# A decoder layer's first normalization: x squared by whole columns, three modulation rows on TensorE

### What is the reference?

```python
c_act = jax.nn.silu(c)                       # c: (1, 1024)
mod = c_act @ w_mod[l] + b_mod[l]            # w_mod: (1024, 9 * 1024)
sh1, sc1, g1, sh2, sc2, g2, sh3, sc3, g3 = jnp.split(mod, N_MOD, axis=-1)
h = modulate(rms_norm(x, norm_ffn1[l]), sh1, sc1)      # x: (1, 1024, 1024)
x = x + FFN_RES_WEIGHT * g1[:, None, :] * swiglu(h, ffn1_gate[l], ffn1_up[l], ffn1_down[l])   # D_FF = 2816
...
def rms_norm(x, g):
    xf = x.astype(jnp.float32)
    y = xf * lax.rsqrt(jnp.mean(xf * xf, axis=-1, keepdims=True) + EPS)
    return (y * g.astype(jnp.float32)).astype(x.dtype)
def modulate(h, shift, scale):
    return h * (1 + scale[:, None, :]) + shift[:, None, :]
def swiglu(h, w_gate, w_up, w_down):
    return (jax.nn.silu(h @ w_gate) * (h @ w_up)) @ w_down
```

### Which lines change?

x is laid out in memory column by column, and one transfer brings a whole column (512 KB) instead of two halves of columns. Squares are taken and added by whole columns (the last one by halves): column 0 squared by VectorE, the others by ScalarE. Both halves' sums over the partitions come after all the columns, as four matmuls of 128x128 against ones for each half. The rows 1, 2 and 3 of the modulation are summed by TensorE, from a transposed layout of these rows, into PSUM; the others stay on VectorE. In each pair the scale comes ahead of the shift. Column 0 is scaled and shifted by halves, straight from PSUM; columns 1 to 7 as whole tiles of 1024. The products of the second pair of chunks no longer stay two columns behind. The chunks 4 and 5 (down) are split right after the last column, no longer between the first inner tiles.

```diff
-EARLY_MODS = [n for c in range(KC) for n in (2 * c, 2 * c + 1)] + list(range(GATE_AT, REST_AT))
+EARLY_MODS = [n for c in range(KC) for n in (2 * c + 1, 2 * c)] + list(range(GATE_AT, REST_AT))
+PE_ROWS = (1, 2, 3)
+ROW_BANK = {1: 6, 2: 2, 3: 3}
+ROW_COLS = HALF // KC
 LATE_MODS = list(range(REST_AT, MODC))
 EARLY_SLOTS = 8
 LATE_PER_STEP = 6
-FIRST_LAG = 2
-WARM_C, WARM_SPREAD = 7, 2
+WARM_C, WARM_TOTAL = 8, 1
 P_SLOTS = 3
-NORM_AT = [0, 2 * KC]
+NORM_AT = [0, KC + 1]
 LAT_AT = 2 * KC
 STD_AT = [0, 2]
 LAT_STD_AT = 4
 GAINS_AT = MODC
 LAT_GAIN_AT = MODC + 3 * KC
 PREV_MASK_AT = LAT_GAIN_AT + 3
-SMALL = PREV_MASK_AT + 1
+C_AT = PREV_MASK_AT + 1
...
-        extra_hi = [sb(f"extra{n}_hi", [P, D], F32R, t_at + at_kb * KB) for n, at_kb in ((3, 40), (5, 32))]
-        extra_lo = [sb(f"extra{n}_lo", [P, D], F32R, t_at + at_kb * KB) for n, at_kb in ((3, 44), (5, 36))]
+        extra_hi = [sb(f"extra{n}_hi", [P, D], F32R, t_at + at_kb * KB) for n, at_kb in ((3, 40), (4, 32))]
+        extra_lo = [sb(f"extra{n}_lo", [P, D], F32R, t_at + at_kb * KB) for n, at_kb in ((3, 44), (4, 36))]
...
+        last_hi = sb("last_hi", [P, D], F32R, tt_at)
+        last_lo = sb("last_lo", [P, D], F32R, diag_at)
+        tt_wide = [sb(f"tt_wide{j}", [P, T], F32, wide_at) for j, wide_at in enumerate((tt_at, u_at))]
...
         def tile_at(s, h, c):
-            return NH2 * c + h if s == 0 else NORM_AT[s] + KC * h + c
+            if s == 0:
+                return c + 1 if c > 0 else h
+            return NORM_AT[s] + KC * h + c
...
+            return m + 1 - sum(n <= m for n in PE_ROWS)
+        def row_ready(m):
+            return (row_summed, PE_ROWS.index(m) + 1) if m in PE_ROWS else (mod_summed, dve_rows(m))
+        def row_sum(m):
...
+            n = EARLY_MODS[m]
+            return ps[:, ROW_BANK[m], 0:1] if m in PE_ROWS else mod_sum[:, n:n + 1]
+        def column_squares(c):
+            n = NH2 * c % KC
+            return first_squares[:, n:n + NH2, :].rearrange("p h t -> p (h t)")
...
-                c = slice(2 * q, 2 * q + 2)
-                sp.dma_start(x[:, c, half(h)], xT[:, c, half(h)]).then_inc(x_landed[KC // 2 * h + q], 16)
+            def load_x(c):
+                sp.dma_start(x[:, c, :], xT[c]).then_inc(x_landed[c], 16)
...
+                    sp.wait_ge(*row_ready(m - EARLY_SLOTS))
                 sp.dma_start(mod_raw[:, m % EARLY_SLOTS, :], w_modT[m]).then_inc(mod_landed[m % EARLY_SLOTS], 16)
...
-            for h in range(NH2):
-                for q in range(KC // 2):
-                    load_x(h, q)
-                    if h == 0 and q == 0:
-                        sp.dma_start(loaded_consts, const_in).then_inc(const_landed, 16)
-                        load_line()
+            for c in range(KC):
+                load_x(c)
+                if c == 1:
+                    sp.dma_start(small[:], small_in).then_inc(small_landed, 16)
+                    sp.dma_start(loaded_consts, const_in).then_inc(const_landed, 16)
+                    load_line()
...
-                pe.wait_ge(square_added, (KC - 1) * (h + 1))
-                token_sums(r_bank(h), tt[:, 1, :] if h else acc[:, 0, :], True, True).then_inc(first_totaled, 1)
+                pe.wait_ge(square_added, KC + h)
+                for b in range(HALF // P):
+                    mm = pe.matmul(ps[:, r_bank(h), blk(b)], tt[:, h, blk(b)], ones, start=True, stop=True)
+                mm.then_inc(first_totaled, 1)
             def keep_warm(count):
                 for _ in range(count):
-                    pe.matmul(ps[:, 3, :], ones, c_act[:, half(0)], start=True, stop=True)
+                    pe.matmul(ps[:, 2, :], ones, c_act[:, half(0)], start=True, stop=True)
+            def sum_row(m):
+                pe.wait_ge(mod_landed[m], 16)
+                for k in range(KC):
+                    mm = pe.matmul(ps[:, ROW_BANK[m], 0:ROW_COLS], mod_raw[:, m, blk(k)], c_wide[:, k, :],
+                                   start=(k == 0), stop=(k == KC - 1))
+                mm.then_inc(row_summed, 1)
...
-                lag = FIRST_LAG
                 for t in range(KC):
                     for h in range(NH2):
                         block(h, 0, t)
-                    for h in range(NH2):
-                        if t >= lag:
-                            block(h, 1, t - lag)
+                    if t == 1:
+                        for k in range(2):
+                            for h in range(NH2):
+                                block(h, 1, k)
+                    elif 1 < t < KC - 2:
+                        for h in range(NH2):
+                            block(h, 1, t)
                 for h in range(NH2):
-                    for k in range(KC - lag, KC):
+                    for k in (KC - 2, KC - 1):
                         block(h, 1, k)
...
+            keep_warm(WARM_TOTAL)
             for h in range(NH2):
                 spread(h)
-            keep_warm(WARM_SPREAD)
+            pe.wait_ge(c_ready, 2)
+            for m in PE_ROWS:
+                sum_row(m)
             for i in range(ITERS):
...
-                act.activation(std[:, n % 4, :], ps[:, r_bank(n), 0:4], ACT.Sqrt, bias=eps[:, 0:1],
+                totals = ps[:, r_bank(n), 0:4]
+                if n < NH2:
+                    totals = ps[:, r_bank(n), :].rearrange("p (b t) -> p b t", b=4)[:, :, 0]
+                act.activation(std[:, n % 4, :], totals, ACT.Sqrt, bias=eps[:, 0:1],
                                scale=1.0 / size).then_inc(std_done, 1)
             def shifted(s, h, c):
                 n = tile_at(s, h, c)
                 act.wait_ge(t_done, n + 1)
-                act.activation(h_hi[:, c, half(h)], tt[:, n % 2, :], ACT.Identity,
+                to, source = h_hi[:, c, half(h)], tt[:, n % 2, :]
+                if s == 0 and c > 0:
+                    to, source = h_hi[:, c, :], tt_wide[c % 2][:]
+                act.activation(to, source, ACT.Identity,
                                bias=mod[:, 3 * KC * s + 2 * c:3 * KC * s + 2 * c + 1]).then_inc(n_hi, 1)
             def first_scale(c):
                 act.wait_ge(scale_bias_ready, 1)
-                act.wait_ge(mod_summed, 2 * c + 2)
-                act.activation(scale_v[:, 0, c:c + 1], mod_sum[:, 2 * c + 1:2 * c + 2], ACT.Identity,
+                act.wait_ge(*row_ready(2 * c))
+                act.activation(scale_v[:, 0, c:c + 1], row_sum(2 * c), ACT.Identity,
                                bias=scale_bias[:, c:c + 1], scale=gain(0)[:, c:c + 1]).then_inc(first_scaled, 1)
             def first_shift(c):
-                act.wait_ge(mod_summed, 2 * c + 1)
-                act.activation(mod[:, 2 * c:2 * c + 1], mod_sum[:, 2 * c:2 * c + 1], ACT.Identity,
+                act.wait_ge(*row_ready(2 * c + 1))
+                act.activation(mod[:, 2 * c:2 * c + 1], row_sum(2 * c + 1), ACT.Identity,
...
+            def first_square(c, cols):
+                act.wait_ge(x_landed[c], 16)
+                if c >= KC // NH2:
+                    act.wait_ge(square_added, max(c - KC // NH2, 1) + 1)
+                act.activation(column_squares(c)[:, cols], x[:, c, cols], ACT.Square).then_inc(first_squared, 1)
             def first_norm():
-                def first_square(h, c):
-                    act.wait_ge(x_landed[KC // 2 * h + c // 2], 16)
-                    if h == 1:
-                        act.wait_ge(square_added, max(c, 1))
-                    act.activation(first_squares[:, c, :], x[:, c, half(h)], ACT.Square).then_inc(first_squared, 1)
-                for c in range(KC):
-                    first_square(0, c)
-                for c in range(KC):
-                    first_square(1, c)
+                for c in range(2, KC - 1):
+                    first_square(c, slice(0, T))
+                for h in range(NH2):
+                    first_square(KC - 1, half(h))
                 for h in range(NH2):
                     deviation(h, D, (first_totaled, h + 1))
+                first_scale(0)
                 hi_part(0, None)
                 for h in range(NH2):
-                    act.wait_ge(r_ready, h + 1)
+                    act.wait_ge(t_done, h + 1)
                     act.activation(r_sb[:, h, :], ps[:, r_bank(h), :], ACT.Copy).then_inc(r_copied, 1)
-                for c in range(KC):
+                hi_part(1, None)
+                first_shift(0)
+                for h in range(NH2):
+                    shifted(0, h, 0)
+                for c in range(1, KC):
                     first_scale(c)
+                    if c == 1:
+                        hi_part(2, None)
                     first_shift(c)
-                    if c == 0:
-                        hi_part(1, None)
-                    for h in range(NH2):
-                        shifted(0, h, c)
-                    if c in (1, 2):
-                        hi_part(c + 1, None)
+                    shifted(0, 0, c)
+                    if c == 1:
+                        hi_part(3, None)
```

(163 more changed lines are left out.)

1 line of the change is left out of this document (removed).

### Where does the old version spend its time?

One profiled execution on the slowest core, in us unless ns is written; L12 is line 12 of the kernel. 1 busy time (PEld: TensorE's weight loads), 2 busy tenths in 40 slices (PEclk: granted clock), 3 DMA queues, 4 the chain that ended last, 5 costly groups with the idle time before them and its releaser, 6 DMA issues.

```text
span 943.3 us, 10699 instructions; the slowest of 8 cores (929.5 to 943.3 us)
## 1 busy us (share of the span) xinstructions
PE 909.6 (96%) x3922; PEld 727.2 (77%) x3922; DVE 698.0 (74%) x963; ACT 380.3 (40%) x622; POOL 156.5 (17%) x109
## 2 busy tenths in 40 slices
PE   7699999999999999999999999999999999899996
PEld 3378888888888888888888888888877766478884
DVE  5998686777677787777877678777488875388775
ACT  5543043341422414224143242331454454386772
POOL 0001910311213112121221122211235000000000
PEclk9899999999999999999999999999999999978887
DMA  8982113240432513324134241340234279179950
GB/s 270 330 250 75 67 46 112 88 157 23 152 95 91 164 35 127 119 90 157 45 112 134 75 155 62 111 134 13 77 134 143 59 219 333 50 230 334 322 184 22
DMA packets 35943, 127.31 MB, mean 135 GB/s; under 512 B 4098, under 2 KB 5298, under 8 KB 35380
## 3 DMA queue, kind: packets, MB, share of 16 engines
q1 hardware_dynamic: 35748, 126.11, 41.0%
q0 software_dynamic: 144, 0.52, 0.2%
HBM read 126.09 MB, written 2.11 MB: 136 GB/s over the span
## 4 chain that ended last, share of the span: by engine, by line
PE 87%; DVE 7%; ACT 1%; DMA 1%; issue 1%; POOL 1%; SPq 1%; DVEq 0%; ACTq 0%; POOLq 0%
PE ps L816 23%; PE ps L817 23%; PE ps L818 23%; PE ps L1259 7%; PE ps L1277 4%; PE ps L1196 1%; DMA x<-xT_in 1%; DVE mod_raw L1838 1%; PE ps L1006 1%; DVE tt L1920 1%; POOL acc L754 1%; PE ps L849 1%; DVE h_lo L1927 1%; PE ps L1124 1%; PE ps L1170 1%
## 5 line engine op out<-in xcount | busy, mean ns | idle before, releaser
L2002 DVE SCALAR_TENSOR_TENSOR x<-ps,gate_v,x 128x512 f32<-128x512 f32 x176 | 129.8, 748 | 46.8 <-PE ps L818 46.0
L1377 ACT ACTIVATE op_hi<-s_sums 128x512 fp32r<-128x512 f32 x72 | 44.5, 629 | 206.7 <-PE ps L818 98.3
L816 PE MATMUL ps<-u_lo,op_hi 128*128 128x512 f32 x288 | 113.3, 393 | 0.0
L817 PE MATMUL ps<-u_hi,op_lo 128*128 128x512 f32 x288 | 112.6, 391 | 0.0
L818 PE MATMUL ps<-u_hi,op_hi 128*128 128x512 f32 x288 | 112.5, 391 | 0.0
L816 PE MATMUL ps<-h_lo,op_hi 128*128 128x512 f32 x288 | 112.4, 390 | 0.0
L818 PE MATMUL ps<-h_hi,op_hi 128*128 128x512 f32 x288 | 112.1, 389 | 0.0
L817 PE MATMUL ps<-h_hi,op_lo 128*128 128x512 f32 x288 | 112.0, 389 | 0.0
L1883 DVE TENSOR_TENSOR op_lo<-w_raw,op_hi 128x512 fp32r<-128x512 f32 x90 | 75.8, 842 | 40.2 <-ACT op_hi L1377 39.1
L1883 DVE TENSOR_TENSOR op_lo<-s_sums,op_hi 128x512 fp32r<-128x512 f32 x72 | 59.7, 838 | 35.4 <-ACT op_hi L1377 35.2
L816 PE MATMUL ps<-t_lo,op_hi 128*128 128x512 f32 x216 | 84.0, 389 | 0.0
(11 more groups left out here) (267 smaller groups left out, 1817.5 us busy)
## 6 DMA issues: line engine op xcount, KB each, us to landing
w_raw<-wstream_in SPq DMA_DIRECT2D x85, 512.0 KB, 4.5
late_raw<-w_modT_in SPq DMA_DIRECT2D x48, 512.0 KB, 3.3
raw_h<-wstream_in SPq DMA_DIRECT2D x36, 512.0 KB, 6.4
mod_raw<-w_modT_in SPq DMA_DIRECT2D x24, 512.0 KB, 9.0
raw_t<-wstream_in SPq DMA_DIRECT2D x21, 512.0 KB, 6.7
x<-xT_in SPq DMA_DIRECT2D x8, 512.0 KB, 9.0
wo_hi<-wo_in SPq DMA_DIRECT2D x1, 3072.0 KB, 12.7
line_dram<-line_row SPq DMA_DIRECT2D x1, 1536.0 KB, 11.9
```

Of the source, the lines that this page charges most:

```text
L816: pe.matmul(psum, wh, al, start=start, stop=False, **group)
L817: pe.matmul(psum, wl, ah, start=False, stop=False, **group)
L1377: act.activation(op_hi[:, m % RING, :], op_source(i, m), ACT.Copy).then_inc(hi_split, 1)
L2002: dve.scalar_tensor_tensor(out=x[:, d, half(h)], in0=ps[:, down_bank(i, n), :], scalar=gate_v[:, 0, d:d + 1], in1=x[:, d, half(h)], op0=AL ...
```

### What were the times without the change?

| | |
|---|---|
| time, median of 2 runs | 946.58 us (945.77 to 947.38) |
| profiled execution | 945.04 us; its slowest core's span 943.3 us |
| spans of cores 0 to 5; of cores 6 and 7 | 929.5 to 931.6 us; 943.3 and 943.2 us |
| granted clock, mean of cores 0 to 5; of cores 6 and 7 | 0.982 to 0.987; 0.966 and 0.964 |
| TensorE, VectorE, ScalarE, GpSimd busy | 96%, 74%, 40%, 17% of the span |
| core 6, 0 to 24 us: TensorE, VectorE, ScalarE busy; DMA | 16.87, 12.27, 13.02 us; 270 GB/s |
| core 6, 24 to 32 us: the same | 5.63, 6.48, 5.15 us; 349 GB/s |
| core 6, 38 to 44 us: TensorE, VectorE busy; granted clock | 4.57, 6.00 us; 0.72 |
| core 6, 56 to 62 us: the same | 6.00, 6.00 us; 1.00 |

### Faster or slower?

Change in run time: -1.2%.

The changed kernel takes 936.38 us (median of 11 runs, 924.94 to 939.29) against 946.39 us before (10 runs); the ratio is 0.9881, with a 95% interval of 0.9827 to 0.9936. That is 10 us less, about 1.1%. In this measurement most runs of both kernels had some cores, mostly two, that lost 12 to 15 us late in the span at a lower granted clock, while the kernel before mostly had none in the last two rounds of experiments (934 us); what follows compares the other cores.

What follows compares the result with a forecast made beforehand. TensorE, busy for 96% of the span, was taken as the bound, its winnable gaps hanging on VectorE. Products 3 us earlier and waits of 6 instead of 9 us bring the first down product 6 us earlier: 941 us, range 935 to 947.

Steps and rivals of the forecast that it cites:

- x lands about 3 us earlier, from larger transfers: Head of the kernel: x lands at 19.8 us; larger pieces should bring that to about 17 us.
- Products start near 29 us, 3 us earlier, held up by the third row sum: TensorE's first product: waits for modulation row 3, about 10 us behind x, and its sums; starts near 29 us, 3 us earlier.
- The waits within the stretch fall from 9 to 6 us: First product to first down product: TensorE should wait some 6 us instead of 9; first down product at 79 us.
- the 3 us as what leaves VectorE: Just ahead of columns 0 and 1: three reductions of 1.22 us, 3.7 us, leave VectorE; whole tiles save a little.
- the missing lag: TensorE's first products: with no lag left, TensorE stands for row sums and each late whole column; part of the 948.5 us case.
- The sum reaches the end: Behind the first down product: nothing has slack to swallow the 6 us, so 946.6 - 6 = 940.6 us.
- The strongest way to the other side: TensorE stands for row sums and late columns, clock stays low in pauses, down products start 2 us later: 948.5 us.

### Why was the prediction right in direction and half in size?

The prediction was 941 us, in a range of 935 to 947; 936.4 us were measured. A gain of under 6 us was forecast and one of 10 us came.

**The main cause.** TensorE's first products were put in another order. Before, the products with the second pair of weight chunks stayed two columns behind; now they start at column 1. They fill the time in which TensorE used to wait for columns 2 and 3. With the old order alone put back into the changed kernel, TensorE waits 6.1 us for column 2 (0.6 us with the new one), the first down product comes at 84.7 us instead of 77.4, and the undisturbed cores (those that lost no 12 to 15 us late in the span) take 929.5 us instead of 921.1 (930.2 before): of 9.1 us, 0.7 are left. The order needs the rest of the change, though: put alone into the kernel before it shortens the stretch from first product to first down product by 1.7 us (53.3 to 51.6), as VectorE then comes 3.1 us late for the down products. So the first down product comes 1.4 us earlier with the order alone, 1.4 us earlier with all the rest alone, and 8.7 us earlier with both. The rest has several parts. The three row sums on TensorE are worth 1.9 us and the transfers by whole columns 1.7 us, as losses at the first down product when one is taken out; they overlap and don't sum to 8.7. A third part was not taken out alone, but shows in the traces: the splits of the two down chunks take 2.3 us of VectorE, and where the order is put in alone they stand right ahead of the tile that comes those 3.1 us late; the change has moved them ahead of the inner tiles. A fourth is TensorE's clock in the spreading, see below.

**x lands about 3 us earlier, from larger transfers: too large.** The last square began at 19.1 us, against 20.5 before (medians of the cores), so 1.4 us, not 3. The prediction read one core, 6, which happened to be the earliest of the eight before.

**Products start near 29 us, 3 us earlier, held up by the third row sum: nearly, and in part by luck.** It was 30.6 against 32.8 us, 2.2 us. The first low tile was begun 3.0 us earlier (29.0 against 32.0 us), but x gave only 1.4 us of that; the spreading of the reciprocal deviations took 1.9 us instead of 3.8, at full clock instead of half, and the prediction had no such term. The part about the third row sum holds: on core 0 the row sums ended at 30.95 us and the first product came at 30.75, while the low tile it needs was begun at 29.07. With these sums on VectorE the first product starts 0.85 us behind the begin of that tile, and here 1.7 us, so the sums hold it up by 0.8 us.

**The waits within the stretch fall from 9 to 6 us: this is the step that failed.** What the stretch holds beyond its products, waits and slow clock together, fell from 9.7 to 3.0 us: the stretch went from 53.3 to 46.6 us, for 43.6 us of products (192 at 0.227 us). Waits alone fell on core 6 from 8.8 to 2.2 us. The prediction took a column as 5.2 us on VectorE against 5.4 us of products, and the 3 us as what leaves VectorE. A column was 4.91 us, but it had been 4.94 before as well. Nothing was won per column. Won was the work at hand while columns 1 to 3 were made, and the prediction named the missing lag only as a danger.

**The sum reaches the end: right.** 844 us follow the first down product before and after.

**The strongest way to the other side** was that TensorE stands for the row sums and its clock stays low. The sums took 5.6 us on core 0 (25.4 to 30.95), but the granted clock was 1.00 in every window from 24 to 90 us, where core 0 had 0.50 to 0.94 between 24 and 36 us before. The sums are work, not a pause. The clock itself explains about 2 of the 8.7 us, as far as the kernel before shows it (in the changed kernel it was not taken out), and they lie ahead of the first product: with dummy products, whose results nothing reads, in the gaps of the kernel before, on the four cores where these held the clock at 1.00, the first down product came 62.5 us behind the last square instead of 64.4. Within the stretch the clock counted for little where TensorE had few products to do: with the three rows on VectorE the stretch was 48.0 us with the clock down to 0.50 to 0.59 between 30 and 36 us, and 47.5 us on cores where dummies held it at 1.00. Where it does count is behind a wait with work in arrears: with the old order of products in the changed kernel, a wait of 6.1 us was followed by a granted clock of 0.51 in 42 to 48 us. The Trainium skill, "TensorE: Matmul & The Clock Gate", section "HAM oscillation — how this bites in real kernels", says that a long enough wait for operands lets the array fall back to its slow clock, so that the next tile starts cold; this trace agrees.

Left open is how the last few us divide between the chunk splits moved behind the last column, the square of column 0 on VectorE and the totals at the end; none was tried alone. Nor is it known why the clock fell in spite of the dummies on the other four cores.

### What carries over to other kernels?

When an engine waits for tiles that another makes one by one, ask first whether work that needs only tiles already there has been put behind: moving it forward costs no instruction. Shorten the producer's chain in the same step, since either alone only moves the bound to the other engine. A chain of waits shows which engine comes last and says nothing of how near the next one is: here it ran along VectorE for 40 us, yet the order on TensorE decided 7 us. Read the start of a stage from all the cores, not from the slowest.

### What did the runs show of the hardware?

- A clock at half rate cost 0.4 us where the engine waited for its next tile anyway: with the three rows on VectorE, 48.0 us from first product to first down product at a clock of 0.50 to 0.59 between 30 and 36 us, 47.5 us at 1.00 with dummies. On cores where it was 0.72 between 36 and 42 us, when more products were at hand, this stretch was 49.3 to 49.6 us with the rows on VectorE. With the old order put back, 82 us were foretold for the first down product from the wait alone and 84.7 measured; that surplus was not taken apart.
- The four products of the spreading took 3.8 us on all eight cores before and 1.9 us on all eight after, at granted clocks of 0.50 and 1.00 (core 0). Dummy products ahead of them did the same in the kernel before on four cores of eight. Dummies have a price too: seven behind the spreading held up the first real product by 1.2 us or more.
- VectorE takes 1.28 us for a scaled tile of 128x1024 and 2 x 0.75 us for its halves, so 0.2 us are saved by each whole tile. The Trainium skill, "VectorE: DVE Perf Modes", section "⚠️ The TRN2 errata — SBUF-src ops pay a fixed extra latency per instruction", says that an instruction of VectorE that reads SBUF pays a fixed extra time, so that one large tile pays it once and many small ones pay it each; the trace agrees in kind. What was saved went into a wait for ScalarE in each column: 4.91 us a column against 4.94.
- The three row sums (24 matmuls with 64 columns, 48 records in the trace) took 5.6 us on TensorE; the three reductions they replace cost VectorE 3.7 us. As TensorE had nothing to do there, the dearer engine was the cheaper place.
